# A two-block transformer layer stack: rotations done by DMA, norm sums in four column strips, the matmul order of the projections, and the places of the mixer steps

**Profile.** The page is one execution under the profiler, slowest core; times in us unless marked ns, Lnnn a source line. Parts: engine busy times, 40 slices in busy tenths (PEclk is TensorE's granted clock), DMA queues, the critical chain, the costliest instruction groups (busy, mean ns, idle before and its releaser), DMA issues.

```text
span 2784.7 us, 40601 instructions
## 1 busy us (share of the span) xinstructions
PE 2726.7 (98%) x15808; PEld 2344.3 (84%) x15808; DVE 1820.8 (65%) x2803; ACT 1289.8 (46%) x2192; POOL 517.7 (19%) x514
## 2 busy tenths in 40 slices
PE   8999999999999999999999999999999999999999
PEld 7788778888878898987778999889998787788988
DVE  7677666646467574755867566675756677784755
ACT  5445564323234353543644344543444676653533
POOL 1002232000003121101303212031120344131211
PEclk9999999999999999999999999999999999999999
DMA  4212114222323464531124565354653101234643
GB/s 176 69 61 94 46 34 150 95 93 91 103 87 85 135 171 133 163 106 50 35 95 133 125 171 131 123 140 114 172 133 104 50 20 46 72 103 131 192 118 109
DMA packets 112782, 296.52 MB, mean 106 GB/s; under 512 B 12624, under 2 KB 14672, under 8 KB 112336
## 3 DMA queue, kind: packets, MB, share of 16 engines
q1 hardware_dynamic: 90864, 250.80, 27.4%
q0 software_dynamic: 21152, 42.08, 8.9%
q10 hardware_dynamic: 576, 1.05, 0.1%
HBM read 291.78 MB, written 2.10 MB: 106 GB/s over the span
## 4 chain that ended last, share of the span: by engine, by line
PE 90%; DVE 6%; ACT 2%; issue 1%; POOL 0%; DMA 0%; SPq 0%; ACTq 0%; DVEq 0%; POOLq 0%
PE ps L505 88%; DVE WL L516 2%; PE ps L508 2%; DVE SC L516 1%; ACT HH L513 1%; DVE X L516 1%; ACT WH L513 1%; DVE SC L528 1%; ACT SC L513 0%; DVE HL L528 0%; DMA WF<-wall 0%; POOL SC L523 0%; DVE SM L534 0%; DVE PTL L516 0%; DVE X2v L516 0%
## 5 line engine op out<-in xcount | busy, mean ns | idle before, releaser
L516 DVE TENSOR_TENSOR WL<-WF,WH 128x1024 fp32r<-128x1024 f32 (+4 forms) x625 | 732.4, 1184 | 312.5 <-ACT WH L513 307.9
L513 ACT ACTIVATE WH<-WF 128x1024 fp32r<-128x1024 f32 (+4 forms) x625 | 581.0, 942 | 655.9 <-PE ps L505 621.2
L505 PE MATMUL ps<-HH,WH 128*128 128x512 f32 (+1 forms) x1104 | 441.5, 400 | 16.7 <-DVE HL L528 14.0
L505 PE MATMUL ps<-HH,WL 128*128 128x512 f32 (+1 forms) x1104 | 432.3, 392 | 0.0
L505 PE MATMUL ps<-HL,WH 128*128 128x512 f32 (+1 forms) x1104 | 432.0, 391 | 0.0
L505 PE MATMUL ps<-AH,WH 128*128 128x512 f32 x880 | 344.9, 392 | 19.4 <-DVE WL L516 15.6
L505 PE MATMUL ps<-AL,WH 128*128 128x512 f32 x880 | 342.7, 389 | 0.0
L505 PE MATMUL ps<-AH,WL 128*128 128x512 f32 x880 | 342.5, 389 | 0.0
L505 PE MATMUL ps<-B,WH 128*128 128x256 f32 x1632 | 299.6, 284 | 1.6 <-DVE WL L516 1.4
L516 POOL TENSOR_TENSOR SC<-SC 128x256 f32<-128x256 f32 (+2 forms) x92 | 109.9, 1201 | 966.7 <-DVE SC L528 961.9
L551 POOL DMA_DIRECT2D WF<-wall x136 | 129.4, 960 | 798.4 <-DMA WF<-wall 786.9
(11 more groups left out here) (322 smaller groups left out, 4757.0 us busy)
## 6 DMA issues: line engine op xcount, KB each, us to landing
WF<-wall SPq DMA_DIRECT2D x313, 512.0 KB, 3.7
WF<-wall SPq DMA_DIRECT2D x253, 256.0 KB, 3.0
WF<-wall POOLq DMA_DIRECT2D x136, 256.0 KB, 4.2
WF<-wall SPq DMA_DIRECT2D x40, 384.0 KB, 3.6
X<-xT POOLq DMA_DIRECT2D x8, 256.0 KB, 3.9
outT<-X POOLq DMA_DIRECT2D x8, 256.0 KB, 2.3
WF<-wall SPq DMA_DIRECT2D x4, 288.0 KB, 12.1
LT<-late POOLq DMA_DIRECT2D x1, 1152.0 KB, 5.5
```

The costliest lines, as they stand in the source:

```text
L505: return self.real.matmul(o, l, r, start=start, stop=stop, skip_group_check=True)
L513: return self.real.activation(o, i, func, bias=bias, scale=scale, accum_out=accum_out)
L516: return self.real.tensor_tensor(o, a, b, op) if self.real is not None else Uncounted()
```

**Starting point.**

| | us |
|---|---|
| median of 3 runs | 2791.16 |
| lowest and highest | 2788.06, 2791.3 |
| the profiled execution, by its own time | 2786.57 |
| its span in the profile | 2784.7 |
| PE busy in it | 2726.7 (98%) |
| DVE, ACT, POOL busy in it | 1820.8, 1289.8, 517.7 |
| mean granted clock of TensorE | 0.997 |

**Computes.**

```python
def rmsnorm(x, w):
    xf = x.astype(jnp.float32)
    y = xf * lax.rsqrt(jnp.mean(xf * xf, axis=-1, keepdims=True) + EPS)
    return (y * w.astype(jnp.float32)).astype(x.dtype)

def apply_rope(x, cos, sin):
    x1, x2 = jnp.split(x.astype(jnp.float32), 2, axis=-1)
    c = cos[None, :, None, :]
    s = sin[None, :, None, :]
    return jnp.concatenate([x1 * c - x2 * s, x2 * c + x1 * s], axis=-1).astype(x.dtype)

    h = rmsnorm(x, norm1_w)
    proj = h @ w_in
    ...
    qn = apply_rope(rmsnorm(nq.reshape(B, S, N_HEADS, N_DH), q_norm_w), cos, sin)
    kc_t = to_groups(apply_rope(rmsnorm(kv_heads(kc), kcmp_norm_w), cos, sin))
    ks_t = to_groups(apply_rope(rmsnorm(kv_heads(ks), kslc_norm_w), cos, sin))
    kw_t = to_groups(apply_rope(rmsnorm(kv_heads(kw), kwin_norm_w), cos, sin))

    # the second block, for each of its two layers l
    x = x + 0.5 * swiglu(rmsnorm_2(x, ffn1_norm[l]), ffn1_w_gu[l], ffn1_w_down[l])
    # l = 0: gated spatial mixer and differential attention (q, k normed and rotated, 64 wide)
    # l = 1: latent attention (8 heads, q, k normed at 96, the last 32 rotated)
    #        and grouped attention (q, k normed and rotated along two axes)
    x = x + mix
    x = x + 0.5 * swiglu(rmsnorm_2(x, ffn2_norm[l]), ffn2_w_gu[l], ffn2_w_down[l])
```

**Patch.**

- The rotation matmul is gone. SyncE instead copies the two halves of each rotated pair of a tile crosswise from SBUF to SBUF by DMA (2 to 8 copies for a head pair), and the sign goes into the table of sines. The copies are issued on the queue that also issues the weight pieces, in between them.
- The norm sums have ones (32 columns) stationary and the squares moving, and write four strips of 32 partitions, one for each 128 tokens. ScalarE takes the root of the 128 x 128 result, a transpose puts tokens on partitions, and VectorE takes the reciprocal out of PSUM.
- A projection does high by high and high by low for all but the last block, then waits for the low half of the weights.
- At the head of a feed-forward the first two pieces each do their first six blocks, before either does its last two.
- Every table of places in the mixers is another.

```diff
+def halves_of(ph, key):
+    lo, hi, half = (64, 96, 16) if ph == "L" and key[0] == "m" else (0, 128, 16 if key[0] == "g" else 32)
+    out = []
+    for at in range(lo, hi, 2 * half):
+        out += [(slice(at, at + half), slice(at + half, at + 2 * half)), (slice(at + half, at + 2 * half), slice(at, at + half))]
+    return out
...
-    stages = ("take", "rot", "squares", "roped", "added", "sums", "root", "widen", "spread", "scaled", "done")
+    stages = ("take", "rot", "squares", "roped", "added", "sums", "root", "flip", "widen", "spread", "scaled", "done")
...
+            def turn(ph, key):
+                y, to = tile(ph, "y", key), KP if key == "mk0" else tile(ph, "s", key)
+                done, before, _ = turn_of[ph, key]
...
+                for o, i in halves_of(ph, key):
+                    e.dma_start(to[o, :], y[i, :]).then_inc(done, 16)
+
+            for phases in ("MN", "D", "LG"):
+                split = [q for ph, stage, key in order[phases] if stage[0] == "w" and stage[-4:] == "_low"
+                         for n in [taken_by(ph, *key)] if n is not None for q in split_after[n]]
+                for ph, stage, key in order[phases]:
+                    if stage == "rot":
+                        if split:
+                            weights(min(split) + NWF)
+                        turn(ph, key)
...
+            weights(len(plan))
+
         def tensor_program(e):
             def project(n, o, moving, made, M=128):
-                wh, wl = wview(WH, n, NWS), wview(WL, n, NWS)
+                wh, wl, last = wview(WH, n, NWS), wview(WL, n, NWS), len(moving) - 1
+                e.wait_ge(*w_high[n])
+                for k in range(last):
+                    for w in made(k):
+                        e.wait_ge(*w)
+                    for i in range(2):
+                        e.matmul(o, wh[:, k, 0:M], moving[k][i], k == 0 and i == 0, False)
                 e.wait_ge(*w_low[n])
-                for k in range(len(moving)):
-                    for w in made(k):
-                        e.wait_ge(*w)
-                    for i, (l, r) in enumerate(three((wh[:, k, 0:M], wl[:, k, 0:M]), moving[k])):
-                        done = e.matmul(o, l, r, k == 0 and i == 0, k == len(moving) - 1 and i == 2)
+                for k in range(last):
+                    e.matmul(o, wl[:, k, 0:M], moving[k][0], False, False)
+                for w in made(last):
+                    e.wait_ge(*w)
+                for i, (l, r) in enumerate(three((wh[:, last, 0:M], wl[:, last, 0:M]), moving[last])):
+                    done = e.matmul(o, l, r, last == 0 and i == 0, i == 2)
                 done.then_inc(*projected(n))
...
+                        if m == 0:
+                            pieces = ((piece["fa"][up0], "a"), (piece["fb"][plain0], "b"))
+                            for n, kind in pieces:
+                                first_six(s, n, ph, kind)
+                            for n, kind in pieces:
+                                last_two(s, n, ph, kind)
...
+            def sums_across(ph, stage, key, p, sq, parts, heads):
+                summing = cc("pair", parts) if heads == 2 else cc("ones", parts)[:, 0:32]
+                for t in range(4):
+                    done = e.matmul_at(32 * t, p[32 * t:32 * t + 32, 0:128], summing, sq[0:parts, 128 * t:128 * t + 128])
+                done.then_inc(*summed(ph, stage, key))
+
+            def flip(ph, stage, key, p, r, rooted_at):
+                e.wait_ge(*rooted_at)
+                e.transpose(p[:, 128:256], r, cc("ident")).then_inc(*flipped(ph, stage, key))
...
-                    e.matmul(bank(ph, "rot", key)[0:parts, :], rot_ap, y[0:parts, :], True, True)\
-                     .then_inc(*rotated(ph, "rot", key))
...
-                    token_sums(ph, "sums", key, bank(ph, "n", key), [tile(ph, "sq", key)], parts, heads)
+                    sums_across(ph, "sums", key, bank(ph, "n", key), tile(ph, "sq", key), parts, heads)
+                elif stage == "flip":
+                    flip(ph, "flip", key, bank(ph, "n", key), roots(ph, "r", key), rooted[ph, "root", key])
...
+            def roots_across(ph, stage, key, p, r, n):
+                e.activation(r, p[:, 0:128], ACT.Sqrt, bias=cc("eps"), scale=1.0 / n).then_inc(*rooted(ph, stage, key))
...
+            def inverse_across(ph, stage, key, p, r, heads):
+                v = r[:, 0:8].rearrange("p (t h) -> p t h", t=4)[:, :, 0:heads]
+                e.reciprocal(v, p[:, 128:256].rearrange("p (t h x) -> p t h x", t=4, h=heads)[:, :, :, 0])\
+                 .then_inc(*widened(ph, stage, key))
...
-                    e.wait_ge(*rotated[ph, "rot", key])
...
+                    e.wait_ge(turn_of[ph, key][0], turn_of[ph, key][2])
```

More of the change, by code:

```diff
@@ L183, in constants, with turned_sign @@
     c["ones"] = np.ones((128, 128), f)
[L184 to L197, removed]
+    c["pair"] = ((i[:, None] < 64) == (np.arange(32)[None, :] < 16)).astype(f)
+    def turned_sign(half):
+        return np.where(i % (2 * half) < half, -1.0, 1.0).astype(f)[:, None]
     def angles(pos, dim):
@@ L241 @@
 M_TURNS = {
[L242 to L253, removed]
@@ L276 @@
[L276 to L283, removed]
@@ L284 @@
[L284 to L287, removed]
+    "source": (58, 61, 68, 69, 129, 135, 137, 144, 168, 169, 170, 174, 266, 268, 282, 284, 237, 240, 241, 250),
+    "ws_high": (63, 139, 841, 829, 229),
+    "ws_low": (804, 154, 25, 207, 251),
+    "take": (74, 148, 188, 278, 253),
+    "rot": (122, 181, 220, 299),
+    "squares": (92, 171, 219, 275),
+    "roped": (143, 184, 232, 301),
+    "added": (84, 195, 261, 294),
@@ new lines @@
+    "sums": (119, 208, 235, 289),
+    "root": (130, 211, 243, 277),
+    "flip": (133, 224, 244, 295),
+    "widen": (121, 218, 249, 293),
+    "spread": (153, 236, 252, 306),
+    "scaled": (155, 239, 256, 312),
+    "done": (196, 262, 263, 323),
+    "x_made": (270, 265),
+    "x_first": (286, 290, 297, 300, 307, 308, 314, 319),
+    "wx_high": (274, 276, 283, 291, 292, 296, 316, 317),
+    "wx_low": (281, 287, 304, 310, 311, 315, 321, 325),
+    "x_bent": (288, 327),
+    "x_turned": (305, 330),
@@ L288 @@
+    "low": (80, 81, 83, 90, 108, 109, 113, 124, 172, 179, 180, 192, 217, 230, 231, 245),
+    "product": (96, 151, 213, 254),
+    "h_squares": (117, 160, 246, 264),
+    "h_take": (128, 161, 242, 303),
+    "h_sums": (126, 199, 247, 273),
+    "h_root": (131, 221, 267, 271),
+    "h_flip": (132, 222, 269, 302),
+    "h_widen": (127, 223, 298, 318),
+    "h_spread": (158, 233, 313, 320),
+    "h_scaled": (177, 234, 328, 336),
 }
 N_TURNS = {
-    "source": (389, 390, 397, 400, 553, 554, 562, 564, 704, 705, 706, 707),
@@ L291 @@
[L291 to L306, removed]
@@ L337 @@
-    "product": (448, 465, 500, 506, 626, 634, 684, 688, 779, 781, 823, 830, 902, 910, 951, 953),
-    "half1": (517, 520, 710, 711, 857, 858, 948, 949),
-    "half2": (545, 546, 713, 728, 864, 866, 946, 947),
-    "parts": (549, 758, 950, 952),
+    "source": (382, 384, 391, 403, 535, 539, 548, 549, 696, 706, 709, 714),
+    "ws_high": (500, 543, 682),
+    "ws_low": (590, 547, 717),
+    "take": (417, 571, 732),
+    "rot": (445, 572, 734),
+    "squares": (433, 573, 740),
+    "roped": (450, 594, 756),
@@ new lines @@
+    "added": (457, 613, 772),
+    "sums": (444, 602, 760),
+    "root": (446, 597, 750),
+    "flip": (451, 610, 765),
+    "widen": (455, 603, 763),
+    "spread": (460, 620, 779),
+    "scaled": (463, 621, 786),
+    "done": (466, 630, 788),
+        "f_part": (326, 350, 337, 341, 376, 377, 378, 413, 432, 434, 456, 459, 471, 477, 485, 499, 512, 514, 526, 538,
+        567, 574, 600, 601, 579, 615, 625, 629, 652, 653, 655, 681, 731, 735, 764, 766, 782, 784, 810, 817, 849, 850,
+        875, 876, 898, 911, 917, 958),
@@ L347 @@
-    "take": (16, 30, 50, 75, 76, 111, 169, 230),
-    "rot": (19, 44, 81, 69, 78, 144, 185, 229),
-    "squares": (18, 37, 56, 66, 99, 110, 175, 227),
-    "roped": (32, 54, 87, 85, 96, 145, 186, 237),
-    "added": (24, 33, 79, 93, 130, 156, 197, 231),
-    "sums": (20, 38, 70, 72, 102, 115, 191, 232),
-    "root": (21, 45, 71, 73, 114, 137, 192, 234),
-    "widen": (35, 43, 88, 84, 123, 151, 190, 238),
-    "spread": (42, 46, 117, 112, 135, 165, 228, 243),
-    "scaled": (58, 57, 129, 126, 150, 170, 236, 249),
@@ new lines @@
+        138, 143, 146, 151, 195, 196, 199, 200),
+    "ws_high": (0, 25, 42, 61, 87, 313, 107, 166),
+    "ws_low": (1, 27, 52, 54, 79, 359, 113, 216),
+    "take": (3, 23, 44, 59, 71, 115, 158, 198),
+    "rot": (26, 37, 46, 60, 89, 134, 193, 215),
+    "squares": (32, 28, 62, 66, 97, 131, 192, 220),
+    "roped": (31, 41, 64, 67, 101, 139, 194, 232),
+    "added": (13, 30, 69, 86, 123, 157, 190, 259),
+    "sums": (34, 29, 72, 73, 111, 136, 204, 236),
+    "root": (38, 47, 83, 81, 118, 135, 197, 248),
@@ new lines @@
+    "flip": (39, 53, 108, 84, 119, 148, 217, 249),
+    "widen": (35, 55, 114, 74, 121, 155, 225, 244),
```

(208 more changed lines are left out.)

425 lines of the change are left out of this document (189 added, 236 removed).

**After the run.** New time over old: 0.9965, so close to no change.

The kernel after takes 2781.17 us (median of 9 runs, 2775.79 to 2786.64), the kernel before in the same rounds 2790.39 us. The ratio is 0.9965, with a 95% interval of 0.9957 to 0.9973: 9.2 us faster, where 52 were forecast.

A forecast was written before the change was run, and what follows sets the result against it. TensorE, busy for 2726.7 of 2784.7 us, was taken to bound the kernel. 2791 - 30 (rotations) - 17 (norm sums) - 10 (low-half waits) + 5 (new waits) = 2739 us, range 2718 to 2765.

The forecast's parts named there:

- The rotations leave TensorE: 30.4 us: TensorE's queue: the three groups of rotation matmuls go altogether, taking off 15.7 + 9.5 + 5.2 = 30.4 us.
- The sums save 11 to 24 us, say 17: Norm sums on TensorE: 42 us become 12 to 25 us of strips plus 6 us of transposes.
- the spread of two heads: Existing two-strip matmuls at 0.071 us a record, about half a transpose's 0.144; taken as a sign that strips overlap.
- I take 10 us off: Projections: two thirds of the matmuls start without the low half; 10 of TensorE's 21.9 us of waits go.
- Give back 5 us for waits on the longer root chain and on copies: Allowance for new waits after the sums and rotations change: 5 us added to the time.
- I expect VectorE to follow: VectorE, busy for only 1820.8 us and given no longer work of note, was expected to keep up with TensorE.
- the steps lie far enough apart: Rotation steps (copy, then squares, sums, root, flip): spaced enough that copies holding TensorE was given little chance; slower overall: 0.05.
- The strongest way to end slower: Copies in the weight-piece queue hold TensorE about 3.0 us for each of 29 rotations: 87 us, 2826 us; slower: 0.05.

**Why the prediction was wrong.**

**In short.** The prediction was 2739 us (2718 to 2765) against a measured 2781.2. The direction was right and the size was not: 9 us came where 52 were expected. The main cause is one that the prediction had weighed and priced too low: the rotations' copies. Leaving them out alone took the changed kernel from 2781.2 to 2759.6 us, so they cost 21.6 us. The second was not in the prediction at all: new tiles moved a shared region of SBUF by 384 bytes, and the matmuls of 512 columns that read from it in the feed-forwards became 2.6% slower (233.0 against 227.1 ns from start to start). Moving it back alone took the changed kernel to 2767.6 us, 13.6 us. With both it took 2749.1 us, which is within the forecast range; the 10 us that are left to 2739 are mostly gains that were set too high, as below.

**"The rotations leave TensorE: 30.4 us."** They did leave, but they held it for 23.4 us. The 30.4 us are the busy times of their groups, and a group's busy time counts the end of each matmul, in which the next one already runs. Busy time divided by the count, which was taken for what one instruction costs TensorE, is thus too much: 0.52 us for a record of a rotation, against 0.40 us from start to start. The same view shows the trap by itself. The group AH,WL (the high half of the activations by the low half of the weights, in the down products) went from 342.5 to 248.6 us busy with the same 880 instructions, only because they now follow each other and their ends overlap within one group; from start to start a matmul had in truth become slower. Before, and after:

```profile
L505 PE MATMUL ps<-AH,WL 128*128 128x512 f32 x880 | 342.5, 389 | 0.0
```

```profile
L503 PE MATMUL ps<-AH,WL 128*128 128x512 f32 x880 | 248.6, 395 | 0.0
```

**"The sums save 11 to 24 us, say 17."** The strips do overlap, as was read off the spread of two heads: without the idle time behind them the old sums held TensorE for 37.6 us and the new ones with their transposes for 21.8 us, 16 us less. But 6.6 us of idle time stand behind the new ones, so with the waits 38.1 us became 28.4 us, 9.7 us less, and with the old sums put back the kernel took 5.1 us more. As a gain in time the term was mis-sized by two to three times. Of the 6.6 us, 3.0 go when the copies are left out.

**"I take 10 us off" for the waits for low halves.** This is right where the order acts. In the three long feed-forward stretches PE's idle time fell from 35 to 24 us. Over the whole kernel the waits for low halves fell only from 21.9 to 18.7 us, as those in the mixers grew; without the copies they are 12.3 us. The gain can't be seen in the time, because in the feed-forwards the slower matmuls took it back: these stretches took 1896 us before and 1894 us after, and 1879 us in the profiled run with the region moved back.

**"Give back 5 us for waits on the longer root chain and on copies", "I expect VectorE to follow", and "the steps lie far enough apart".** This is the step that failed: the copies alone cost 21.6 us. A rotation needs 2 to 8 copies at some 0.6 us of issuing each, behind whatever weight pieces stand in the same queue, and then 1.4 to 2 us to land. In 14 places VectorE had reached the product with the sines, which reads the copy, before the copy had landed, and it waited there 33.5 us in all. It took its instructions in order: in one such place a softmax's reciprocal, for which GpSimd waited and TensorE for GpSimd, stood behind a sine product that had waited 4.29 us for its copies. With the copies left out, TensorE's waits for reciprocals fell from 10.0 to 3.1 us and those for low halves from 18.7 to 12.3. The forecast looked at how busy VectorE is (65%) and concluded that it would follow; what counts is what it stands behind. Idle time of TensorE in the mixers rose from 9 to 32 us (17 without the copies), and the clock was granted at its half for 39.8 us in all, against 17.0 before and 19.6 without the copies.

**"The strongest way to end slower": the copies in the queue of the weight pieces, 87 us.** The copies were the right suspect. They did not hold TensorE by late weight pieces, though, but by VectorE. The price of 3 us for each of 29 rotations was too high: the measured 21.6 us are 0.74 us for each, although the eight copies of one rotation took 6.4 us from the first issue to the last landing. 15 of the rotations found VectorE busy with other work long enough, and the four waits in mixer D, 6.2 us together, cost next to nothing.

**The account.** 23.4 us of rotations, 9.7 of sums and 11 of idle time came off; 13.6 us of slower matmuls and 21.6 us of copies came back. That makes 9 us, as measured. It is a sum of parts from different views and its close fit is in part luck: the two last parts share 3 us, and the 28.4 us of new sums hold 6.6 us of waits, 3 of which are the copies' and so are counted twice. The places of the steps, which all changed, and the new order of the projections were not tried by themselves; mixer D is 12 us shorter, and what of that the places give is open.

**What to carry to other kernels.**

Take what a group of matmuls costs from the starts of neighbours, not from its busy time: the second counts the ends that overlap, and for the norm sums it was 10% too high here, and for the rotations 30%. A copy by DMA that replaces a matmul is free only if the engine that reads it comes late enough: add up the weight pieces ahead of it in its queue, the issuing of every copy and the landing, and look at what else stands behind the reader in its in-order queue. And when a change adds or drops a tile in SBUF, compare the pace of the matmuls that it didn't touch; if it changed, look at where their operands moved.

**What the runs showed of the hardware.**

- The pace of the matmuls of 512 columns on split halves (fp32r in the kernel) depends on where the moving operand starts: 227 ns from start to start with the region of SBUF that holds it at byte 138880 of a partition, 233 ns at 138496 and at 139008, at the full clock. It was worth 13.6 us in one kernel and 14.3 us in the other. The rule behind it, and its cause, are open. The matmuls of 256 columns from the same region stayed at 119 to 120 ns.
- Issuing one copy from SBUF to SBUF of 32 to 64 KB on the queue of SyncE took a median of 0.59 us for either size, where a weight piece from HBM took 0.33 us, so a rotation in eight copies of 32 KB took twice as long to issue (4.94 us) as one in four of 64 KB (2.4 us).
- Four f32 matmuls to four strips of 32 columns and their repeats cost 0.42 us a norm sum (18.6 us for 44), where the old form cost 0.87 us; the transpose that turns the result back costs 0.22 us with its waits.
